# Splitting the next weight slab ahead of the gate in a SwiGLU loop

### What does this kernel compute?

```python
def swiglu(h, w_in, w_out):
    g, u = jnp.split(h @ w_in, 2, axis=-1)
    return (jax.nn.silu(g) * u) @ w_out

# modulation, once per layer and for both kinds of token
mx = jnp.split((silu_c @ w_mod[i] + b_mod[i])[:, None, :], N_MOD, axis=-1)
x = x + 0.5 * mx[2] * swiglu(rms_norm(x, g) * (1 + mx[1]) + mx[0], w_in, w_out)
```

### What was edited?

In each step of the feed-forward loop, ScalarE splits the next slab's high part right after the step's slab is done, ahead of the SiLU instead of behind the hidden tile's rounding. VectorE does one modulation product and the slab's low part ahead of the gated product, and the second modulation product between the gated product and the hidden tile's low part.

```diff
                     with act.Fori(0, size - 1, 2) as i:
                         for j in range(2):
                             act.wait_ge(slab_done, i + (w + j + 1))
+                            act.wait_ge(raw_loaded[(w + j) % 2], i * 8 + 16 * ((w + j + 2) // 2 + 1))
+                            act.activation(w_hi[:, (w + j) % 2], raw[:, (w + j) % 2],
+                                           ACT.Copy).then_inc(hi_ready, 1)
                             act.activation(sil[:, (f + j) % 2, 0:nt], ps[2 * ((f + j) % 2)][:, 0:nt],
                                            ACT.Silu).then_inc(sil_ready, 1)
                             act.wait_ge(pair_free, i + (f + j + 3))
                             act.activation(h_hi[:, ds(i + j, 1), 0:nt].rearrange("p a n -> p (a n)"),
                                            prod[:, (f + j) % 2, 0:nt], ACT.Copy).then_inc(hhi_ready, 1)
-                            act.wait_ge(raw_loaded[(w + j) % 2], i * 8 + 16 * ((w + j + 2) // 2 + 1))
-                            act.activation(w_hi[:, (w + j) % 2], raw[:, (w + j) % 2],
-                                           ACT.Copy).then_inc(hi_ready, 1)
...
                     with dve.Fori(0, size - 1, 2) as i:
                         for j in range(2):
                             slot = (f + j) % 2
+                            if phase in mods:
+                                mod_dot(2 * j, i * 8 + 16 * (n0 // 4 + 1), i * 2 + (n0 + 2 * j))
+                            split_lo(w + j + 2, (w + j) % 2, i)
                             dve.wait_ge(sil_ready, i + (f + j + 1))
                             dve.tensor_tensor(prod[:, slot, 0:nt], sil[:, slot, 0:nt], ps[2 * slot + 1][:, 0:nt],
                                               ALU.mult).then_inc(pair_free, 1)
                             if phase in mods:
-                                mod_dot(2 * j, i * 8 + 16 * (n0 // 4 + 1), i * 2 + (n0 + 2 * j))
+                                mod_dot(2 * j + 1, i * 8 + 16 * (n0 // 4 + 1), i * 2 + (n0 + 2 * j + 1))
                             dve.wait_ge(hhi_ready, i + (f + j + 1))
                             hi = h_hi[:, ds(i + j, 1), 0:nt].rearrange("p a n -> p (a n)").bitcast(F32)
                             lo = h_lo[:, ds(i + j, 1), 0:nt].rearrange("p a n -> p (a n)")
                             dve.tensor_tensor(lo, prod[:, slot, 0:nt], hi, ALU.subtract).then_inc(hid_ready, 1)
-                            split_lo(w + j + 2, (w + j) % 2, i)
-                            if phase in mods:
-                                mod_dot(2 * j + 1, i * 8 + 16 * (n0 // 4 + 1), i * 2 + (n0 + 2 * j + 1))
```

### Where does the old version spend its time?

The page is one execution under the profiler, slowest core; times in us unless marked ns, Lnnn a source line. Parts: engine busy times, 40 slices in busy tenths (PEclk is TensorE's granted clock), DMA queues, the critical chain, the costliest instruction groups (busy, mean ns, idle before and its releaser), DMA issues.

```text
span 1770.0 us, 24324 instructions
## 1 busy us (share of the span) xinstructions
PE 1664.0 (94%) x9022; PEld 1435.0 (81%) x9022; DVE 1181.7 (67%) x2002; ACT 611.7 (35%) x829; POOL 125.9 (7%) x71
## 2 busy tenths in 40 slices
PE   5999999999958899999999999999999869989996
PEld 4788888888836698888888898888888857889996
DVE  5778778778787768777787763553434875565555
ACT  3321221234456542222212342222222445444434
POOL 0000000003755000000000000000000122000000
PEclk9999999999958999999999999999999979999998
DMA  7755554532210015555555323422223212035543
GB/s 279 269 203 190 192 197 180 202 131 96 75 45 1 1 49 207 210 195 196 190 190 194 138 96 112 162 106 95 95 95 118 77 67 72 29 140 189 179 177 119
DMA packets 45717, 245.91 MB, mean 139 GB/s; under 512 B 5200, under 2 KB 6352, under 8 KB 25424
## 3 DMA queue, kind: packets, MB, share of 16 engines
q1 hardware_dynamic: 45648, 244.98, 38.4%
HBM read 243.92 MB, written 1.05 MB: 138 GB/s over the span
## 4 chain that ended last, share of the span: by engine, by line
PE 83%; DVE 12%; ACT 3%; issue 1%; DMA 1%; POOL 0%; ACTq 0%; SPq 0%; DVEq 0%; POOLq 0%
PE ps L1420 15%; PE ps L1422 14%; PE ps L1429 14%; PE ps L1268 10%; PE ps L1270 10%; PE ps L1269 10%; PE ps L1294 3%; PE ps L1492 2%; PE ps L1458 2%; DVE w_lo L963 1%; PE ps L1534 1%; DVE rt L834 1%; DVE work L866 1%; DVE ps L1074 1%; DVE a_lo L874 1%
## 5 line engine op out<-in xcount | busy, mean ns | idle before, releaser
L1420 PE MATMUL ps<-a_hi,w_hi 128*128 128x512 f32 (+1 forms) x1280 | 451.5, 363 | 3.1 <-ACT w_hi L574 3.1
L1422 PE MATMUL ps<-a_lo,w_hi 128*128 128x512 f32 (+1 forms) x1280 | 451.1, 363 | 0.0
L963 DVE TENSOR_TENSOR w_lo<-raw,w_hi 128x2048 fp32r<-128x2048 f32 x144 | 329.2, 2288 | 86.8 <-ACT w_hi L574 49.2
L1420 PEld LDWEIGHTS ps<-a_hi,w_hi 128*128 128x128 f32 x1280 | 241.6, 189 | 41.5 <-issue 2.5
L1268 PE MATMUL ps<-h_hi,w_lo 128*128 128x512 f32 (+1 forms) x776 | 269.3, 347 | 3.1 <-DVE w_lo L963 3.0
L1422 PEld LDWEIGHTS ps<-a_lo,w_hi 128*128 128x128 f32 x1280 | 241.6, 189 | 37.3
L1429 PE MATMUL ps<-a_hi,w_lo 128*128 128x512 f32 (+1 forms) x1280 | 269.0, 362 | 0.0
L1269 PE MATMUL ps<-h_lo,w_hi 128*128 128x512 f32 (+1 forms) x776 | 267.9, 345 | 0.0
L1270 PE MATMUL ps<-h_hi,w_hi 128*128 128x512 f32 (+1 forms) x776 | 267.9, 345 | 0.0
L1429 PEld LDWEIGHTS ps<-a_hi,w_lo 128*128 128x128 f32 x1280 | 220.0, 189 | 37.4
L568 ACT ACTIVATE work<-ps 128x512 f32<-128x512 f32 (+1 forms) x88 | 47.9, 544 | 486.6 <-PE ps L1429 466.9
(11 more groups left out here) (215 smaller groups left out, 2036.2 us busy)
## 6 DMA issues: line engine op xcount, KB each, us to landing
raw<-wstream SPq DMA_DIRECT2D x157, 1024.0 KB, 4.9
mring<-wmod SPq DMA_DIRECT2D x144, 512.0 KB, 3.5
xT<-tokens SPq DMA_DIRECT2D x4, 512.0 KB, 5.3
cb<-cond SPq DMA_DIRECT2D x1, 1024.0 KB, 6.9
out<-spare SPq DMA_DIRECT2D x8, 128.0 KB, 1.9
cst<-consts SPq DMA_DIRECT2D x1, 449.0 KB, 7.1
vec<-vecs SPq DMA_DIRECT2D x1, 174.0 KB, 7.1
ccol<-cond_cols SPq DMA_DIRECT2D x1, 8.0 KB, 1.6
```

Source lines behind the costliest of these rows:

```text
L963: dve.tensor_tensor(w_lo[:, slot], raw[:, slot], w_hi[:, slot].bitcast(F32), ALU.subtract).then_inc(lo_ready, 1)
L1420: pe.matmul(bank, hi, a_hi[:, k, 0:nt], start=k == 0, stop=False, skip_group_check=True)
L1422: pe.matmul(bank, hi, a_lo[:, k, 0:nt], start=False, stop=False, skip_group_check=True)
```

### How long did it take before?

| | |
|---|---|
| median of 3 runs | 1774.77 us (1771.83 to 1775.36) |
| profiled execution, its own time | 1771.83 us |
| its span | 1770.0 us |
| granted TensorE clock, mean | 0.97 |
| TensorE (PE) matmuls busy | 1664.0 us, 94% |
| weight loads (PEld) busy | 1435.0 us, 81% |
| VectorE (DVE) busy | 1181.7 us, 67% |
| ScalarE (ACT) busy | 611.7 us, 35% |
| share of the chain that ended last | PE 83%, DVE 12%, ACT 3% |

### What was predicted before the run?

TensorE, busy 94% of the span, was taken as the bound; +4.5 us at the four starts, +2.4 at group ends with modulation products and +0.5 at the last feed-forward's ends made about +7: 1781.5 us, range 1775 to 1788.

### What happened to the run time?

Slower: a run takes 0.79% more time than it did.

The changed kernel takes 1788.49 us in the median of 4 runs (1782.25 to 1791.41), against 1775.0 us in the median of 4 before (1771.83 to 1775.36): a ratio of 1.0079, 95% interval 1.0052 to 1.0104, so 13.5 us slower. The profiled execution has a span of 1789.4 us at a mean granted TensorE clock of 0.965; before it was 1770.0 us at 0.970. So the two traces lie further apart than the medians, by 19.4 us: the one before is of its fastest execution, the one after of one with a low clock.

A forecast was written before the change was run, and what follows sets the result against it.

The forecast's parts named there:

- the start of the last feed-forward: First two slabs of the last feed-forward: the product that frees the bank was to come 1.5 us later.
- Nothing is gained or lost in mid-group: Steady steps inside a group: weights ready sooner with nobody waiting, later product still inside a 10.9 us step.
- The product comes 4.9 us after the slab: Each step: high split 1.9, low split 2.3, then 0.7 us, so the product bank comes free about 4.9 us late.
- The first three starts: Starts of the feed-forwards before the last, whose first two slabs end close together: about 1 us lost at each.
- The ends of the groups of six with modulation products: Last hidden tile: low part 8.0 us after the step, needed at 6.8; 1.2 us lost in each of two stages.
- The ends in the last feed-forward: Group ends there: about 2 to 3.5 us lost, up to 3.0 returned by vanished low-part waits, so +0.5 us.

### Why was the prediction wrong in size?

The prediction was that TensorE would lose about 7 us, at the starts of feed-forwards and at the ends of groups, and none in between. The direction and both places were right; the measured loss, 13.5 us, was about twice the sum. Three steps failed: the start of the last feed-forward, where the sum had no loads of ScalarE's function table (1.5 us forecast, 2.7 measured); the group ends there (0.5 forecast, 2.2 measured); and the granted clock, for which it had no term.

The main cause is VectorE's low split of a weight slab, with a modulation product ahead of it where there is one, in front of the gated product. It makes the product late, which frees the banks, and the low hidden part that follows it. TensorE's waits for the product, the low hidden part and the split weights rose from 6.1 to 16.9 us. With ScalarE's early split kept, the table loads out and VectorE in its old order they were 7.6 us and the kernel took 1.0021 times as long as the one before (1.0007 to 1.0035); with VectorE's new order in the same kernel 14.8 us and 1.0071 (1.0044 to 1.0097). With the old order in the first two steps of a feed-forward and the last two of a group, and the new one only in between, the ratio was 1.0013 (0.9996 to 1.0029), no difference that can be told.

Point by point:

- *Nothing is gained or lost in mid-group.* Right: the steady part of the first feed-forward took 293.67 us after 293.76. The weights come sooner there, and nothing waits for them.
- *The product comes 4.9 us after the slab.* Right: 4.9 us at the start of the first feed-forward, from 59.32 to 64.24.
- *The first three starts cost about 1 us each.* Right, though the figure was put without a working: TensorE's waits there grew from 1.3 to 2.5, from 0.2 to 1.2 and from 0.2 to 1.2 us.
- *The start of the last feed-forward costs 1.5 us.* Mis-sized: the wait grew from 1.4 to 4.1 us, by 2.7. The sum had the two splits and the product, 1.9 + 2.3 + 0.4 us, and no table load. Before, ScalarE loaded the SiLU's table ahead of the slab's end, in idle time. After, the copy of the high split came first and got a load of its own, 1.28 us on the path, and the SiLU a second one. With one SiLU run ahead of the loop the loads went and the wait was 2.8 us, 1.4 more than before: the term was right but for the load. The loads ran in the three pairs of steps that follow too, and TensorE took 12.04 us instead of 11.52 from one pair to the next, twice: 1.0 us more that the sum did not have.
- *The ends of the groups of six with modulation products cost 1.2 us each.* Right: 1.0 and 1.1 us.
- *The ends in the last feed-forward cost 2 to 3.5 us, of which up to 3.0 come back as the waits for low weight parts go: 0.5 us.* Mis-sized: the waits for the low hidden part were 1.0, 0.8 and 2.4 us, 4.2 in all, and those for the low weight part fell by 2.0, not 3.0: 2.2 us. With the old order in the last two steps of each group they were gone, and the low weight part was waited for 3.5 us.
- *The granted clock.* The sum had no term for it. The two traces differ by 19.4 us; of these the waits are 10.8. About 7 us more go with stretches at half the granted clock: about 1.5 us at the start of the first feed-forward, right behind its wait of 2.5 us, about as much behind the 4.1 us wait of the last one, and 4.0 us in the first mixer's attention. Between the medians, 13.5 us apart, less is left beside the waits: 2.7 us. The runs spread accordingly: 1782.25 us at a mean clock of 0.970, 1791.41 at 0.964. At 0.970 the kernel before took 1771.8 to 1773.9 us, so there the change costs 8 to 10 us, about what the waits are.

How far the change makes the low clock is only in part shown. In the last feed-forward, the waits of 4.1 us (in two traces) and 2.8 us (with one SiLU run ahead of the loop) all had a low stretch right behind them, and waits of 1.4 us or less, in four traces, had none. The wait of 2.5 us in the first feed-forward had one in a single trace of three: between 64 and 68 us the clock was 0.57 in the changed kernel, and 1.00 with the SiLU ahead of the loop and with the old order in the last two steps of each group. The attention's low stretch does not follow the size of the waits, and its cause stays open. A clock of 0.66 between 560 and 580 us stands in the traces of the changed kernel (waits of 16.9 us), of the kernel with the old order in the first two steps of each feed-forward (10.7), of that with ScalarE's early split alone (7.6) and of that with the new order in mid-group alone (7.3). With the SiLU ahead of the loop (14.8) it was 0.91 there, and with the old order in the last two steps of each group (13.0) 1.00 between 556 and 576 us. Executions of the kernel before differ in clock as well (0.965 to 0.971). So that part can't be put down to the change with certainty.

### What carries over to other kernels?

When work is put ahead on an in-order engine, price what it pushes back, by who waits for it at the edges of a loop: an operation that is free in the middle, where a step leaves 10.9 us, can be on the path at the first steps, where it had 2 to 4 us here, and at the last step of a group of six in the earlier feed-forwards, where it had 6.7. Look for table loads too. With the SiLU first in the loop body, the first load lay in idle time; with the copy first, it stood behind the semaphore that the step waits for. The new body also begins with two waits instead of one, and whether that or the function decides the place was not tried apart. And where waits of the bounding engine are lengthened, give the range room on the slow side for its clock; here 10.8 us more of waits came out as 13.5.

### What did the runs show of the hardware?

A load of ScalarE's table took 1.28 us and the SiLU followed 0.01 us behind it. In the first group of the last feed-forward, the changed loop had two loads to a pair of steps, one ahead of a copy, where one was enough before. The Trainium skill, in "ScalarE activation tables: per-element evaluation and per-set limits", section "Table sets in the compiler and the runtime", says that the back end places the loads per block. The trace agrees in so far as the loads stood in the loop's body and ran again in each of its four passes. What the loop is entered with counts too: with the SiLU's table in place before it, the loop held no load.

TensorE came out of its 4.1 us wait at the full clock and fell to half of it a little later. Windows of the changed kernel, behind that wait:

```profile
1584.00:1588.00 4.00, 0.81 (x7) 0.61 (x6) 1.76 (x1) 3.87 (x4) 0.00 (x0) 1.00 0.00 0
1588.00:1592.00 4.00, 3.08 (x18) 3.08 (x19) 2.05 (x4) 2.49 (x3) 0.00 (x0) 0.73 0.53 178
1592.00:1596.00 4.00, 4.00 (x30) 4.00 (x30) 2.29 (x3) 0.42 (x1) 0.00 (x0) 0.84 0.52 166
1596.00:1600.00 4.00, 4.00 (x36) 4.00 (x35) 0.22 (x1) 3.43 (x3) 0.00 (x0) 1.00 0.44 184
```

The mean granted clock of the slices is 1.00, 0.73, 0.84 and 1.00; between 1590 and 1593 the narrow matmuls start 0.21 us apart instead of 0.12. That is the lower of the two levels, 1.2 GHz, for a stretch in which TensorE was already busy again. In the kernel before, behind its wait of 1.4 us at the same place, the clock stayed at 1.00:

```profile
1574.00:1578.00 4.00, 3.51 (x29) 3.52 (x30) 2.89 (x3) 1.48 (x4) 0.00 (x0) 1.00 0.22 29
1578.00:1582.00 4.00, 4.00 (x35) 4.00 (x35) 2.75 (x3) 3.04 (x3) 0.00 (x0) 1.00 0.59 238
```

In the attention a low stretch came in some executions and not in others. Two windows at about the same place of the first mixer, the first of the changed kernel, the second of the kernel with the old order at the group ends:

```profile
560.00:580.00 20.00, 17.94 (x75) 14.20 (x75) 14.37 (x34) 13.26 (x35) 10.96 (x9) 0.66 0.00 0
```

```profile
556.00:576.00 20.00, 15.70 (x96) 12.43 (x95) 18.52 (x43) 15.68 (x44) 10.66 (x9) 1.00 0.00 1
```

The code is the same in both, the granted clock 0.66 and 1.00.
